# The router of a hybrid encoder reads rows before their norm, and its steps move a quarter of a tile earlier

## The diff under test

The router reads the rows x1 before the norm. The weights g of the norm are multiplied into the router's weights once, on GpSimd; the factor rstd of a row goes into the scale of the softmax's Exp, and the negated maximum, its bias, is multiplied by rstd on VectorE. The "turn" step no longer waits for the norm. In the list of steps "turn" moves from behind sum piece 1 to behind piece 0, "top" and "route" from behind piece 2 to behind piece 1, "place" from behind piece 3 to behind piece 2. The norm of the last tile moves behind nine steps of the last choices. The first split of tile 2 moves ahead of the last two pieces of tile 1. The last match_replace of two of the three groups of choices, whose result nothing reads, is left out, and the choices are spread in other numbers. The matmuls on the identity that occupy TensorE (`keep_clock`, 16 calls at the last "place" but one) become 14 calls ahead of the last turn and 8 behind it.

```diff
-        self.steps = [(*group, what) for group in paired + joint + last for what in range(3)]
-        counts = [3 * len(group) for group in (paired, joint, last)]
+        steps = [[(*group, what) for group in groups for what in range(3)] for groups in (paired, joint, last)]
+        steps[1].pop()
+        steps[2].pop()
+        self.steps = sum(steps, [])
+        counts = [len(group) for group in steps]
...
-              ("pieces", 5): [("rows", 0), ("sum", 1, 2), ("sum", 1, 3)]}
+              ("pieces", 5): [("rows", 0), ("split", 4), ("sum", 1, 2), ("sum", 1, 3)]}
...
-    BEHIND = {2 * BC: (2, 1, 8, 1, 1), 2 * BC + 1: (2, 1, 7, 1, 0), 2 * BC + 2: (2, 1, 8, 1, 1), NT - 1: (2, 1, 6, 1, 1)}
-    for t in range(NT + 2):
-        behind, ahead = (BEHIND.get(n, (0,) * 5) for n in (t, t - 1))
-        if t + 1 < NT:
+    FIRST_TILE = 2 * BC
+    SCORED = {FIRST_TILE: (2, 1, 5, 3), FIRST_TILE + 1: (2, 1, 5, 4), FIRST_TILE + 2: (2, 1, 5, 4), NT - 1: (2, 1, 3, 4)}
+    for t in range(NT + 1):
+        behind = SCORED.get(t, (0,) * 4)
+        scored = [t - 1] if t > 2 else []
+        if t + 1 < NT and t != 1:
             tiles.append(("split", 2 * t + 2))
         if t < NT:
             tiles.append(("sum", t, 0))
         if t == 2:
             tiles.append(("turn", 0))
+        tiles += [("turn", n) for n in scored]
         if t < NT:
             tiles.append(("sum", t, 1))
         if t == 2:
-            tiles += [("top", 0), ("route", 0)]
-        if 1 < t <= NT:
-            tiles.append(("turn", t - 1))
+            tiles += [("top", 0), ("route", 0), ("turn", 1)]
+        tiles += [step for n in scored for step in (("top", n), ("route", n))]
         if t < NT:
             tiles.append(("sum", t, 2))
         if t == 2:
-            tiles.append(("place", 0))
-        if 1 < t <= NT:
-            tiles += [("top", t - 1), *choose(ahead[3]), ("route", t - 1), *choose(ahead[4])]
+            tiles += [("place", 0), ("top", 1), ("route", 1)]
+        tiles += [("place", n) for n in scored]
+        tiles += choose(behind[3])
         if t < NT:
             tiles.append(("sum", t, 3))
-        if 1 < t <= NT:
-            tiles.append(("place", t - 1))
+        if t == 2:
+            tiles.append(("place", 1))
         if t < NT:
             tiles.append(("rows", t))
         if t + 1 < NT:
             tiles.append(("split", 2 * t + 3))
         if t < NT:
-            tiles += [("square", t), *choose(behind[0]), ("mean", t), *choose(behind[1]), ("norm", t), *choose(behind[2])]
+            tiles += [("square", t), *choose(behind[0]), ("mean", t), *choose(behind[1])]
+            if t < NT - 1:
+                tiles.append(("norm", t))
+            tiles += choose(behind[2])
     tiles = [step for step in tiles if not any(step in steps for steps in beside.values())]
-    tiles += [("back", 0), *choose(3), ("merge", 0), *choices, ("merge", 1)]
+    left = choose(joint - sum(map(sum, SCORED.values())))
+    tiles += [*left, ("back", 0), *choose(3), ("merge", 0), *choose(6), ("norm", NT - 1), *choices, ("merge", 1)]
...
             elif kind == "turn":                                    # TensorE
-                pe.wait_ge(normed, t + 1)
+                if t == NT - 1:
+                    pe.wait_ge(added, 2 * (NT - 1))
+                    keep_clock(pe, SUMS[NT % 2][0], ident, 14)
+                pe.wait_ge(added, 2 * t + 2)
...
-                        mm = pe.transpose(TURNS[b][:, n * P:(n + 1) * P], h2[t % 2][:, at:at + P], ident[:])
+                        mm = pe.transpose(TURNS[b][:, n * P:(n + 1) * P], x1[t % 2][:, at:at + P], ident[:])
                     mm.then_inc(turned, 1)
+                if t == NT - 1:
+                    keep_clock(pe, SUMS[NT % 2][0], ident, 8)
...
-                if t == NT - 2:
-                    pe.wait_ge(added, 2 * (NT - 1))
-                    keep_clock(pe, SUMS[NT % 2][0], ident, 16)
...
-                act.activation(e_row, LOGITS[:, 0:EXPERTS], ACT.Exp, bias=top[:, t:t + 1],
+                act.activation(e_row, LOGITS[:, 0:EXPERTS], ACT.Exp, bias=top[:, t:t + 1], scale=rstd[:, t:t + 1],
...
             if kind == "mean":                                      # GpSimd
+                if t == 0:
+                    pool.wait_ge(r_in, 32)
+                    pool.tensor_tensor(mem.router[:], mem.router[:], mem.g_cols[:].unsqueeze(2).to_broadcast([P, DT, EXPERTS]),
+                                       ALU.mult).then_inc(weighted, 1)
...
             elif kind == "top":                                     # VectorE
...
+                dve.tensor_tensor(top[:, t:t + 1], top[:, t:t + 1], rstd[:, t:t + 1], ALU.mult).then_inc(scaled, 1)
```

More of the change, by code:

```diff
@@ L178, in start_signals, with build @@
             eng.sem_inc(s.sem, s.start)
-def build(nc, x_s, x_p, g_mix, w_in, lq1, lk1, lq2, lk2, subln, lb_cols, hg_norm, w_out, g_ffn,
+def build(nc, x_s, x_p, g_mix, w_in, lq1, lk1, lq2, lk2, subln, lb_cols, hg_norm, w_out, g_cols, g_ffn,
           w_router, w_gate, w_up, w_down, g_final, masks_in, dist_in, ident_in, out_p, out_s):
@@ L196, in build @@
         with ExitStack() as mixer:
-            mix(nc, mixer, x_s, x_p, g_mix, w_in, lq1, lk1, lq2, lk2, subln, lb_cols, hg_norm, w_out, g_ffn, w_router,
+            mix(nc, mixer, x_s, x_p, g_mix, w_in, lq1, lk1, lq2, lk2, subln, lb_cols, hg_norm, w_out, g_cols, g_ffn, w_router,
                 masks_in, dist_in, ident_in, ident, minus_half, psum, banks, aff, aff_last, shares, index, index_cols, gate_cols, h2_dram, y_dram, turned_dram)
@@ L321, in mixer_memory @@
     low_raw = sb("w_raw", [P, 3, HALF, P])
-    o.router = sb("router", [P, DT, EXPERTS])
+    o.router, o.g_cols = sb("router", [P, DT, EXPERTS]), sb("g_cols", [P, DT])
     s.mixT = sb("mixT", [P, 2 * HEADS, T])
@@ L684, in turning, with mix @@
     return out
-def mix(nc, ctx, x_s, x_p, g_mix, w_in, lq1, lk1, lq2, lk2, subln, lb_cols, hg_norm, w_out, g_ffn, w_router,
+def mix(nc, ctx, x_s, x_p, g_mix, w_in, lq1, lk1, lq2, lk2, subln, lb_cols, hg_norm, w_out, g_cols, g_ffn, w_router,
         masks_in, dist_in, ident_in, ident, minus_half, psum, banks, aff, aff_last, shares, index, index_cols, gate_cols, h2_dram, y_dram, turned_dram):
@@ L704, in mix @@
     a_p = attention(sem, 1, T_PROMPT, w_in, dist_in, consts, banks, mem_p, h_p)
-    o = project_out(sem, (x_s, x_p), w_out, g_ffn, w_router, consts, banks, mem_o, aff, aff_last, shares, index, index_cols, gate_cols, h2_dram, y_dram, u_p.signals["lo_done"], h_p, a_p)
+    o = project_out(sem, (x_s, x_p), w_out, g_cols, g_ffn, w_router, consts, banks, mem_o, aff, aff_last, shares, index, index_cols, gate_cols, h2_dram, y_dram, u_p.signals["lo_done"], h_p, a_p)
     o_early, o_beside, o_tiles = o.stages
@@ L1668, in attention, with project_out @@
                   "weighed": weighed, "w_turned": w_turned})
-def project_out(sem, xs, w_out, g_ffn, w_router, consts, banks, mem, aff, aff_last, shares, index, index_cols, gate_cols, h2_dram, y_dram, rows, before_h, before):
+def project_out(sem, xs, w_out, g_cols, g_ffn, w_router, consts, banks, mem, aff, aff_last, shares, index, index_cols, gate_cols, h2_dram, y_dram, rows, before_h, before):
     NT = N_TOK // P
@@ L1687, in project_out @@
     highest, exped, inverse, shared, shares_turned, placed = (plain(s) for s in ("highest", "exped", "inverse", "shared", "shares_turned", "placed"))
+    weighted, scaled = plain("weighted"), plain("scaled")
     chosen = Rounds(plain("chosen"), aff, aff_last, shares, index)
@@ L1734, in project_out @@
     choose = lambda n: list(itertools.islice(choices, n))
-    BEHIND = {2 * BC: (2, 1, 8, 1, 1), 2 * BC + 1: (2, 1, 7, 1, 0), 2 * BC + 2: (2, 1, 8, 1, 1), NT - 1: (2, 1, 6, 1, 1)}
-    assert sum(sum(BEHIND[t]) for t in (2 * BC, 2 * BC + 1)) <= pairs and sum(map(sum, BEHIND.values())) == joint
-    for t in range(NT + 2):
-        behind, ahead = (BEHIND.get(n, (0,) * 5) for n in (t, t - 1))
-        if t + 1 < NT:
+    FIRST_TILE = 2 * BC
[4 more added lines that the diff above has]
+        if t + 1 < NT and t != 1:
             tiles.append(("split", 2 * t + 2))
@@ L1774, in early_loads @@
         sp.dma_start(mem.router[:], w_router).then_inc(r_in, 16)
+        sp.dma_start(mem.g_cols[:], g_cols).then_inc(r_in, 16)
     def late_loads(sp):
@@ L1835, in body @@
                         at = (4 * b + n) * P
-                        mm = pe.transpose(TURNS[b][:, n * P:(n + 1) * P], h2[t % 2][:, at:at + P], ident[:])
+                        mm = pe.transpose(TURNS[b][:, n * P:(n + 1) * P], x1[t % 2][:, at:at + P], ident[:])
                     mm.then_inc(turned, 1)
+                if t == NT - 1:
+                    keep_clock(pe, SUMS[NT % 2][0], ident, 8)
             elif kind == "top":
                 if t == 0:
-                    pe.wait_ge(r_in, 16)
+                    pe.wait_ge(weighted, 1)
                 pe.wait_ge(h_turned, 2 * (t + 1))
@@ L1909, in body @@
             elif kind == "route":
```

(10 more changed lines are left out.)

## The program it belongs to

```python
x = x + mixer(h, ...)                       # ends in "... @ w_out"
h = rms_norm(x, norm_ffn_g)                 # x * rsqrt(mean(x*x) + EPS) * g
x = x + expert_choice_ffn(h, ...)

def expert_choice_ffn(h, w_router, w_gate, w_up, w_down):
    cap = EC_CAPACITY * n_tok // N_EXPERTS  # 128 of 1024 rows, 64 of 512
    aff = jax.nn.softmax(flat @ w_router, axis=-1)
    g, idx = lax.top_k(aff.T, cap)          # each expert takes its best rows
    ...
```

## The kernel as it stood

| what | value |
|---|---|
| median of three runs | 2134.82 us |
| the profiled execution: its own time, its span | 2126.35 us, 2124.6 us |
| busy share of the span: TensorE, VectorE, ScalarE, GpSimd | 94%, 66%, 52%, 17% |
| mean granted clock of TensorE | 0.98 |
| 1000 to 1110 us: TensorE busy, granted clock | 104.03 us, 0.94 |
| 1110 to 1162 us: TensorE busy, granted clock | 52.00 us of 52, 1.00 |
| 1162 to 1190 us: TensorE busy, VectorE busy, granted clock | 9.80 us, 24.39 us, 0.63 |
| granted clock, 1023.0 to 1025.6 us, then to 1032.4 us, then to 1045 us | 1.00, 0.50, 1.00 |
| one matmul of a sum piece, start to start, at full and at half clock | 0.23 us, 0.43 us |

### One profiled run, no edit

The page is one execution under the profiler, slowest core; times in us unless marked ns, Lnnn a source line. Parts: engine busy times, 40 slices in busy tenths (PEclk is TensorE's granted clock), DMA queues, the critical chain, the costliest instruction groups (busy, mean ns, idle before and its releaser), DMA issues. The chain is left out here.

```text
span 2124.6 us, 43647 instructions
## 1 busy us (share of the span) xinstructions
PE 2005.6 (94%) x16136; PEld 1756.6 (83%) x16136; DVE 1405.2 (66%) x2519; ACT 1108.2 (52%) x1983; POOL 366.9 (17%) x589
## 2 busy tenths in 40 slices
PE   7999998999999999898899599999999999999996
PEld 6877876788887777767788599999999999999995
DVE  5366476676776656766227576777777777778785
ACT  5322322466667333565222266666666766667774
POOL 1223223000000223001221101111111111111333
PEclk9999999999999999999899699999999999999998
DMA  5211100100021222211332467877878787888995
GB/s 186 81 36 33 36 27 17 44 16 25 25 70 33 63 60 86 66 50 70 119 116 97 178 217 261 261 253 254 257 253 261 247 266 245 262 274 284 343 332 181
DMA packets 183466, 317.83 MB, mean 150 GB/s; under 512 B 11872, under 2 KB 82016, under 8 KB 183328
## 3 DMA queue, kind: packets, MB, share of 16 engines
q1 hardware_dynamic: 169984, 281.06, 39.3%
q0 software_dynamic: 8608, 30.68, 5.8%
q10 hardware_dynamic: 4736, 4.19, 0.7%
HBM read 279.97 MB, written 35.91 MB: 149 GB/s over the span
## 5 line engine op out<-in xcount | busy, mean ns | idle before, releaser
L2368 DVE TENSOR_TENSOR we_lo<-raw,we_hi 128x1024 fp32r<-128x1024 f32 x384 | 465.9, 1223 | 203.5 <-ACT we_hi L2293 202.5
L2259 PE MATMUL psum<-x_parts,we_hi 128*128 128x384 f32 x2048 | 586.3, 360 | 3.2 <-DVE x_parts L2375 3.2
L2261 PE MATMUL psum<-x_parts,we_lo 128*128 128x192 f32 x2048 | 513.9, 251 | 0.0
L2293 ACT CAST we_hi<-raw 128x1024 fp32r<-128x1024 f32 x384 | 400.4, 1054 | 185.2 <-PE psum L2261 96.5
L2261 PEld LDWEIGHTS psum<-x_parts,we_lo 128*128 128x128 f32 x2048 | 392.8, 192 | 0.6
L2259 PEld LDWEIGHTS psum<-x_parts,we_hi 128*128 128x128 f32 x2048 | 386.3, 189 | 4.1 <-DVE x_parts L2375 3.5
L612 PE MATMUL psum<-hT_hi,w_hi 128*128 128x512 f32 x512 | 214.0, 418 | 0.7 <-issue 0.7
L614 PE MATMUL psum<-hT_hi,w_lo 128*128 128x512 f32 x512 | 201.5, 394 | 0.0
L613 PE MATMUL psum<-hT_lo,w_hi 128*128 128x512 f32 x512 | 201.2, 393 | 0.0
L134 POOL TENSOR_TENSOR carried_pool<-minus_half 128x1 f32<-128x1 f32 x47 | 17.0, 362 | 630.5 <-ACT result_s L2335 490.9
L614 PEld LDWEIGHTS psum<-hT_hi,w_lo 128*128 128x128 f32 x512 | 97.0, 189 | 21.7
(11 more groups left out here) (335 smaller groups left out, 3964.1 us busy)
## 6 DMA issues: line engine op xcount, KB each, us to landing
raw<-in_w_gate SPq DMA_DIRECT2D x128, 512.0 KB, 4.7
raw<-in_w_up SPq DMA_DIRECT2D x128, 512.0 KB, 6.8
raw<-in_w_down SPq DMA_DIRECT2D x128, 512.0 KB, 4.9
w_raw<-in_w_in SPq DMA_DIRECT2D x96, 256.0 KB, 2.8
y_rows<-x SPq DMA_DIRECT2D x12, 512.0 KB, 2.6
h_rows<-h SPq DMA_DIRECT2D x12, 512.0 KB, 2.9
y<-y_rows SPq DMA_DIRECT2D x12, 512.0 KB, 7.8
w_raw_s<-in_w_in SPq DMA_DIRECT2D x16, 256.0 KB, 2.9
```

The source lines that it names most:

```text
L2259: pe.matmul(out[:, 0:2 * SLOTS], w_hi[:, s, at], x_parts[p][:, k, :, :], start=(k == 0), stop=False, skip_group_check=True)
L2261: mm = pe.matmul(out[:, SLOTS:2 * SLOTS], w_lo[:, s, at], x_hi[p][:, k, :], start=False, stop=(k == DT - 1), skip_group_check=True)
L2293: act.copy(w_hi[:, n % PARTS, :], raw[:, s, :]).then_inc(hi.sem, 1)
L2368: dve.tensor_tensor(w_lo[:, n % PARTS, :], raw[:, n % RAW, :], w_hi[:, n % PARTS, :].bitcast(F32), ALU.subtract).then_inc(lo.sem, 1)
```

## On the chip

Run time went up by 1.2%.

| | before | after |
|---|---|---|
| median | 2132.27 us (4 runs) | 2157.62 us (4 runs, 2156.05 to 2160.09) |
| ratio, 95% interval | | 1.0122, 1.0105 to 1.0140 |
| the profiled execution, its span | 2126.35 us, 2124.6 us | 2156.05 us, 2154.2 us |
| mean granted clock | 0.98 | 0.976 |
| one tile of tiles 3 to 10 | 13.79 us | 17.4 to 17.6 us, once 18.94 us |

The changed kernel is 25.3 us slower by the medians, 1.2%. The page of its profile begins with the span and the busy times.

A forecast was written before the change was run, and what follows sets the result against it. The prediction took the tile stage to be bound by TensorE, so step order decides. It summed 14.4 + 26 - 6.3 - 0.5 = +34 us, took +29 us and forecast 2164 us, range 2137 to 2174.

The forecast's parts named there:

- The wait: Tiles 3 to 10: TensorE idles for ScalarE's cast, both copies and the pipeline's refill, 1.8 us a tile, 14.4 us slower.
- none of the gaps was hidden: Tiles 3 to 10, opposite case: half of the new gaps hidden, clock held in all tiles, -3 us, 2132 us.
- The clock: Tiles 3 to 10: clock drops as in tile 2, 1 us in the router, 2.3 us in pieces behind, 26 us slower.
- the gap and the router together: Tiles 3 to 10: gap and router last 3.6 us together, so the same clock drop as in tile 2 was expected.
- Tile 2: Tile 2: the 4.24 us wait for its first split and 2.1 us of slow pieces after it go, 6.3 us off.
- The end: Last tile: norm leaves the way to the last turn, filler replaces the half-clock router, norm returns inside last rounds; net 0.5 us off.
- the step from 34 down to 29 us: Tiles 3 to 10: +34 us if every tile loses its clock, +8 if none; most taken to lose it, +29 us.

## Review

### Why the prediction was right, and where its sizes were off

The main cause of the 25.3 us is the order of ScalarE's steps in tiles 3 to 10. The change puts the transposes of the last tile (step "turn") ahead of sum piece 1 and the router right behind piece 1, but leaves ScalarE's cast for the next tile (step "split"), which has to wait for the end of piece 1, ahead of the copies of the transposes that the router needs. So TensorE waits for the cast and both copies in each of the eight tiles, and its clock falls behind each wait. With that cast moved behind the copies in tiles 3 to 10, and all the rest of the change kept, the kernel took 2130.3 us instead of 2157.6 (before: 2132.3 in those runs, 2131.2 beside this one), the waits were gone and the clock stood at 1.00 in these tiles.

Point by point:

- **The wait.** The prediction was 1.8 us for each of 8 tiles, 14.4 us, read off a tile of the kernel before that already had this order. The changed kernel's trace has eight waits of 1.68 us. With the gap filled to its end by eight wide matmuls, so that the clock held and only the wait's price was left, the eight tiles took 127.2 us, against 111.7 us with the cast moved: 15.5 us. Right in mechanism and size; none of the gaps was hidden.
- **The clock.** The prediction expected it to fall in most of these tiles, 3.3 us each, 26 us for eight. It fell in all eight, but cost 14.0 us (141.2 us for the eight tiles, against 127.2 with the clock held): this is the term that was mis-sized. The prediction copied tile 2 of the kernel before, where the stretch at the lower clock lasted 6.8 us and took in most of the router (2.71 us instead of 1.85), the eight transposes behind it (1.95 us instead of 1.03) and then some eight matmuls of the sum. In the new tiles it lasted some 3.4 us in seven cases of eight, and only once about as long as in the model (6.7 us, the tile of 18.94 us). It mostly began behind the router (1.96 us in five tiles, 2.03 to 2.62 in three), and in the seven tiles it slowed five to eight matmuls of the sum from 0.23 to 0.43 us. The Trainium skill, in "TensorE: Matmul & The Clock Gate", section "HAM oscillation — how this bites in real kernels", describes a kernel whose wait for a DMA in every tile of its loop cost it the clock again in each. The trace agrees, eight times in eight, though the waits on that page are of some 3 to 5 us and those here of 1.68.
- **What caused the fall.** The prediction spoke of the gap and the router together, 3.6 us. Far less idle time was enough: with the idle time cut from 1.68 to 0.34 us by matmuls on the identity, or to 0.28 us by six wide ones, the clock still fell in six of eight tiles; with eight wide ones and no idle time it fell in none. Neither the long gap nor the kind of filler decides. Whether the last 0.28 us of idle time or the work put in its place does was not separated.
- **Tile 2.** The prediction took off 6.3 us for the wait of 4.24 us for the first split of tile 2, which the change makes earlier, and the slow pieces behind it. From the end of the part before the tiles (the heads' last transposes) to the tile's end the trace has 7.1 us less. The kernel before with nothing changed but that split made earlier took 6.6 us less (4 to 10), 3.8 us of it in this stretch by the traces.
- **The end.** A net gain of 0.5 us was predicted for the later norm and the filler. Against the one profile of the kernel before the end is 1.2 us shorter, but two other kernels with the old end took 25.5 us there, as against 25.4 with the new one. So the traces give 0.1 us, and so small a term can't be told in the times.
- **What was missing.** The change allocates a tile of 32 bytes a partition ahead of almost all others of the mixer. The kernel before with that unused tile alone took 5.4 us more (3.6 to 8.1), and moving the tile behind the others in the change with the cast moved took 6.1 us off (from 0.9 to 7.0 us under the kernel before). The prediction costed instructions and order, not addresses.

The terms as the profiles show them, with the 5.4 us of the unused tile, add up to 15.5 + 14.0 - 7.1 - 0.1 + 5.4 = 27.7 us, against 25.3 us measured (22 to 30). That the forecast of 29 us came so close is in part luck. A clock term that was 12 us too large stood against a cost of 5 us that was not seen, and the step from 34 down to 29 us was taken for tiles that would keep their clock, and none of the eight did.

How the change would have served without its two faults is measured too: with the cast behind the copies and the tile allocated last it took 7.0 us less than the kernel before, 0.9966 (0.9952 to 0.9980). The times don't set that apart from what the earlier split gives alone (6.6 us). In the traces a tile of tiles 3 to 10 takes 13.79 us in both and in the kernel before, so moving the router a quarter of a tile earlier gains nothing there. What the traces add is in tile 2, 21.5 us against 24.8 with the earlier split alone, because the transposes no longer wait for the norm.

### What to carry to other kernels

When a step moves earlier on one engine, follow it through the program order of every engine that serves it: a step that waits for something later, and that stands ahead of it in a shared list, undoes the move and adds a wait. Look for a place in the old profile that already has the new order, and read both the wait and the clock behind it there, but size the loss of clock by the work that follows in the new place. Allocating a new small tile can cost time by itself, as it did here ahead of the big ones: put it behind them, or time the old kernel with the tile alone before judging the rest.

### What the runs showed of the hardware

- A short idle time was enough to bring TensorE's granted clock to its lower level. With 0.28 us of it ahead of 16 narrow matmuls (1.96 us), between stretches of wide matmuls, the clock fell for some 3.4 us in six of eight tiles, and with 1.68 us in eight of eight. With the same narrow matmuls (1.94 us) and two more wide ones in place of the idle time it fell in none. Why it held in just two tiles with 0.28 us was not found.
- Filling most of a gap gained little: 1.50 us of matmuls on the identity or 1.56 us of wide ones in a gap of 1.7 us left six of eight falls. Only the filler that covered the gap to its end worked, and it hid only the fall of the clock: the wait still cost 15.5 us.
- In the kernels whose tiles lie 32 bytes higher in each partition, TensorE's matmuls of 512 columns in the mixer take about 1% longer (398 ns on average instead of 394, 423 instead of 418) and a tile of the last stage 0.18 us longer (13.97 us instead of 13.79). The expert part, whose memory is laid out anew, is not affected (389 and 390 ns both before and with the unused tile, for all but its first group of these matmuls, which has 396 in both). The page "SBUF — State Buffer" of the Trainium skill, section "Operand start alignment", says of its alignment rule that it is about legality and that its runs timed nothing; the price shown here stands beside that. Which operand pays, and whether 64 bytes would cost the same, was not tried.
